# Choosing the first tile's experts in three parts, and gathering the first slots from two heads

**Trace summary.** How to read it: one execution, slowest core, us unless ns; L and a number is a source line. 1 busy time by engine, 2 the same in 40 slices (tenths; PEclk the granted TensorE clock), 3 DMA queues, 4 the chain that set the end, 5 groups by cost and what they waited for, 6 DMA issues and landing times. The chain is left out here.

```text
span 3533.0 us, 41784 instructions
## 1 busy us (share of the span) xinstructions
PE 2733.7 (77%) x15518; PEld 1227.3 (35%) x15518; DVE 2085.2 (59%) x4857; ACT 829.4 (23%) x1940; POOL 973.2 (28%) x868
## 2 busy tenths in 40 slices
PE   7999889998666556656589998999986575566654
PEld 4555656565211101111055456555642121011110
DVE  4975631167696676555469566311766957765554
ACT  1126730032322111111111266300322221111111
POOL 0000410013445444444200004000234454444442
PEclk9999999998866665565699999999987566656565
DMA  5231542339999999999942315423599999999997
GB/s 230 102 107 61 192 156 109 153 148 417 420 417 419 421 418 417 417 421 421 399 160 99 123 62 189 170 95 133 204 421 420 417 417 421 418 418 417 421 420 305
DMA packets 135067, 1022.30 MB, mean 289 GB/s; under 512 B 15296, under 2 KB 17024, under 8 KB 25292
## 3 DMA queue, kind: packets, MB, share of 16 engines
q0 software_dynamic: 110592, 805.36, 55.1%
q1 hardware_dynamic: 20400, 201.50, 14.9%
q10 hardware_dynamic: 3872, 12.78, 1.1%
HBM read 1015.48 MB, written 4.10 MB: 289 GB/s over the span
## 5 line engine op out<-in xcount | busy, mean ns | idle before, releaser
L2393 DVE CUSTOM_DVE_ANT_0 arena<-arena 128x1024 f32<-128x1024 f32 x768 | 927.5, 1225 | 555.7 <-DMA arena<-in_experts_dram,arena 552.1
L1980 POOL DMA_INDIRECT arena<-in_experts_dram,arena x768 | 866.4, 1128 | 1218.4 <-PE bank L2201 879.7
L2201 PE MATMUL bank<-arena 128*32 128x512 f32 x3072 | 648.7, 991 | 686.9 <-DVE arena L2405 686.9
L2024 ACT COPY arena<-bank 128x512 f32<-128x512 f32 x544 | 298.3, 593 | 962.4 <-PE bank L2123 936.9
L2201 PEld LDWEIGHTS bank<-arena 128*32 128x32 f32 x3072 | 110.1, 151 | 1118.0 <-DVE arena L2405 868.2
L2123 PE MATMUL bank<-hn,consts 32*32 32x512 f32 x2240 | 331.3, 763 | 0.0
L899 DVE SCALAR_TENSOR_TENSOR arena<-arena,vec 128x399 f32<-128x399 f32 (+1 forms) x576 | 315.5, 630 | 0.0
L1003 PE MATMUL bank<-hT,arena 128*128 128x384 f32 x896 | 293.1, 490 | 10.0 <-PEq L662 10.0
L1685 PE MATMUL bank<-hT,arena 128*128 128x384 f32 x768 | 255.7, 487 | 0.0
L1003 PEld LDWEIGHTS bank<-hT,arena 128*128 128x128 f32 x896 | 171.6, 192 | 129.4 <-issue 12.9
L1852 DVE TENSOR_TENSOR arena<-bank,arena 128x384 f32<-128x384 f32 x32 | 17.9, 558 | 299.9 <-PE bank L1685 299.9
(11 more groups left out here) (273 smaller groups left out, 2828.0 us busy)
## 6 DMA issues: line engine op xcount, KB each, us to landing
arena<-in_w_big_dram SPq DMA_DIRECT2D x84, 2048.0 KB, 9.3
arena<-sums_scratch ACTq DMA_DIRECT2D x24, 512.0 KB, 4.9
arena<-in_experts_dram,arena POOLq DMA_INDIRECT x768, 15.0
arena<-mod_scratch SPq DMA_DIRECT2D x8, 1024.0 KB, 12.7
arena<-in_w_uq_dram SPq DMA_DIRECT2D x6, 768.0 KB, 4.5
arena<-in_w_ukv_dram SPq DMA_DIRECT2D x2, 1024.0 KB, 4.8
arena<-in_h0T_dram SPq DMA_DIRECT2D x2, 1024.0 KB, 5.6
out_new_state_dram<-arena SPq DMA_DIRECT2D x8, 256.0 KB, 3.2
```

The lines of the kernel that those rows point to most:

```text
L1980: nc.gpsimd.indirect_dma_start(row(k), None, io["experts"], bass.IndirectOffsetOnAxis(ap=ei[:, t % 2, column(t, n):column(t, n) + 1], axis ...
L2024: K.took(nc.scalar.copy(spread_h[:, SPREAD_PLACES[place], c * 512:(c + 1) * 512], K.bank(name)[:, :]), name)
L2201: mm = nc.tensor.matmul(K.ps[ACC[c]][32 * a:32 * a + 32, :], Z[:, j % 2, a, 28 - 4 * r:60 - 4 * r], rw[:, D + c * 512:D + (c + 1) * 512], ...
L2393: nc.vector.tensor_tensor_reduce(out=U_rows, in0=U_rows, in1=spread_h[:, SPREAD_PLACES[spread_places()[n_use][0]], :], scale=1.0, scalar=0 ...
```

**Timings so far.**

| what | value |
|---|---|
| time, median of 3 runs | 3546.84 us (3540.75 to 3547.39) |
| the profiled execution: its own time | 3535.32 us |
| its span in the trace | 3533.0 us |
| TensorE busy | 2733.7 us (77%) |
| VectorE busy | 2085.2 us (59%) |
| ScalarE busy | 829.4 us (23%) |
| gathers (queue q0) | 805.36 MB, 55.1% of the DMA engines' span |
| gather issues | 768, median 15.0 us from issue to landing |
| mean granted TensorE clock | 0.803 of full speed |

**Task.**

```python
def peer(h, w_q, keys, u, v):          # h: tokens x 1024
    q = (hb @ w_q).reshape(PEER_BLOCK, PEER_HEADS, 2, PEER_DQ // 2)   # 8 heads
    s = jnp.einsum('thid,ikd->thik', q, keys)                         # 128 scores per head and half
    s1, i1 = lax.top_k(s[:, :, 0], 16)
    s2, i2 = lax.top_k(s[:, :, 1], 16)
    cand = (s1[..., :, None] + s2[..., None, :]).reshape(PEER_BLOCK, PEER_HEADS, 256)
    sc, ci = lax.top_k(cand, 16)
    e = (jnp.take_along_axis(i1, ci // 16, axis=-1) * 128
         + jnp.take_along_axis(i2, ci % 16, axis=-1))                 # 8 x 16 experts per token
    g = jax.nn.softmax(sc, axis=-1)
    act = jax.nn.gelu(jnp.einsum('thkd,td->thk', u[e], hb), approximate=False) * g
    return jnp.einsum('thk,thkd->td', act, v[e])
```

**Patch.** Tile 0's experts are chosen in three parts: heads 0-1 ahead of the gather, heads 2-3 and heads 4-7 between the first twelve batches. The slots follow: 32 from the first part, 32 from the second, 64 from the third. A part of two heads has one slot for each spread instead of two. The first part's permutation stands between two of the late output products instead of within the third query chunk, its exponentials ahead of ScalarE's three copies of those products, and the first product of the second query chunk alone is ahead of the first scores (before: two). Scores get smaller places of their own, a few buffers move, and ScalarE holds spreads back behind the gelu while a part is being placed.

```diff
         if step == "PS":
             G.add(("ps", 0, i), "act")
         if step == "PERM":
-            G.add(("perm", 0, 0), "dve")
+            G.add(("perm", 0, i), "dve")
         if step == "SPREAD":
             for c in range(2):
                 for u in i:
...
     yield "PQ0", 1
     yield "PS", 1
     yield "SPREAD", (0, 1, 2, 3)
-    for h, t in OUT_LATER:
+    yield "OUT", OUT_LATER[0]
+    yield "PERM", PARTS[0][1]
+    for h, t in OUT_LATER[1:]:
         yield "OUT", (h, t)
-    yield "PERM", 0
     yield "PQ0", 2
     yield "PS", 2
     yield "PQ0", 3
...
     yield "N2", 2
+PARTS = [(0, (0,)), (0, (1,)), (0, (2, 3)), (1, (0, 1, 2, 3)), (2, (0, 1, 2, 3))]
+PART_PIECES = 10
+
+
+def rounds(part):
+
+    return [part] if len(part) < 4 else [part[:2], part[2:]]
+
+
+def rounds_before(i):
+
+    return sum(len(rounds(part)) for _, part in PARTS[:i])
+
+
 def gather_order(t):
     out = []
-    for qs in [(0, 1), (2, 3)] if t == 0 else [(0, 1, 2, 3)]:
+    for qs in [part for x, part in PARTS if x == t]:
         turn = [(r, q) for r in range(8) for q in qs]
         out += [(*turn[(b + a) % len(turn)], a) for b in range(len(turn)) for a in range(4)]
     return out
...
 def column(t, n):
     r, q, a = gather_order(t)[n]
-    return 64 * (q // 2) + 8 * r + 4 * (q % 2) + a if t == 0 else 16 * r + 4 * q + a
+    qs = next(part for x, part in PARTS if x == t and q in part)
+    return 32 * qs[0] + 4 * len(qs) * r + 4 * (q - qs[0]) + a
 def spreads(t):
...
     return out
-PARTS = [(0, 0), (0, 1), (1, None), (2, None)]
-PART_PIECES = 10
 QUERIES = (1, 1, 2, 1, 2, 1, 2, 1, 2, 1, 1, 1)
 QUERY_ORDER = [8, 9, 10, 11, 12, 13, 14, 15, 0, 1, 2, 3, 4, 5, 6, 7]
 FIRST_TODO = len(QUERIES)
...
     for t in range(T):
         quads, first, last = spreads(t)
         assert [u for u in range(len(quads)) if first[u] < BATCH] == [0, 1, 2, 3]
-        placing = ["GATES", "PERM", "REST", "PLACE"]
-        todo = [("PIECE", 0, 1)] * PART_PIECES + [(what, 0, 1) for what in placing if what != "REST"] if t == 0 else []
+        placing = ["GATES", "PERM", "PLACE"]
+        todo = []
+        for x, part in PARTS[1:] if t == 0 else ():
+            if x == t:
+                todo += [("PIECE", t, part)] * PART_PIECES + [(what, t, part) for what in placing]
         own = len(todo)
         if t < T - 1:
             todo += [("SCORES", t + 1, c) for c in range(4)]
-            todo += [("PIECE", t + 1, None)] * (2 * PART_PIECES) + [(what, t + 1, None) for what in placing]
+            part = next(part for x, part in PARTS if x == t + 1)
+            todo += [("PIECE", t + 1, part)] * (2 * PART_PIECES) + [(what, t + 1, part) for what in placing]
         total, done = len(todo), 0
         def due(b):
...
 def gelu_first():
-    held = []
+    held, placing = [], False
     for step, t, i in expert_order():
-        if step == "PQ":
+        placing = step == "PERM" or placing and step != "PLACE"
+        if step == "PQ" or step == "SPREAD" and placing:
             held.append((step, t, i))
             continue
         yield step, t, i
...
     assert last_batch(ROW_G) < G_BATCHES
     qT0 = K.at(o + 2816, 16, P)
     qT1 = K.at(o + 4864, 16, 2 * P)
-    part_space = [[K.at(K.pool_n - 2 * D, D), K.hn[:, 0, :]]] + [[K.at(o + 9216, D), K.at(o + 10240, D)]] * 2
+    first_scores = [K.at(K.pool_n - 2 * D, 512), K.at(27688, 512), K.hn[:, 0, 0:512], K.hn[:, 0, 512:D]]
     spread_h = K.at(o + 13312, NH, D)
     merged = K.at(A_FREE, KD, TOK)
     gated = K.at(A_FREE + 3072, 2, 512)
...
     spare = {0: K.at(o + 11264, 2 * D), 1: K.at(K.pool_n - 2 * D, 2 * D), ROW_C: K.at(o + 2816, 2 * D),
              ROW_G: K.at(o + 768, 2 * D), ROW_E: K.at(o + 4864, 2 * D), ROW_S: K.at(o + 9216, 2 * D)}
     st = K.st
+
+    def score_space(t, qs):
+
+        if t == 0:
+            return first_scores[qs[0]] if len(qs) == 1 else K.hn[:, 0, :]
+        return K.at(o + 9216 + 512 * qs[0], 512 * len(qs))
     def row(k):
         if k in spare:
...
             pool.wait_ge(S["x_added"], 3)
             for t in range(T):
                 for n in range(SLOTS):
-                    if n == 0 or (t, n) == (0, SLOTS // 2):
-                        pool.wait_ge(S["routed"], 1 + PARTS.index((t, (1 if n else 0) if t == 0 else None)))
+                    for i, (x, part) in enumerate(PARTS):
+                        if x == t and n == 32 * part[0]:
+                            pool.wait_ge(S["routed"], 1 + i)
                     own = t * SLOTS + n
                     k = ROW_OF[own]
                     old = use_before(own)
...
             take_queries(1)
             take_scores(0, 1)
             take_spread(0, (0, 1, 2, 3))
+            soft(*PARTS[0])
             for i in range(3):
                 take_out(i)
-            soft(0, 0)
             take_queries(2)
             take_scores(0, 2)
             act.wait_ge(S["x_added"], 4)
...
             K.wait_bank(pe, ("ps", 0, 0))
             K.wait_bank(pe, ("pq0", 1))
             K.wait_weights(pe, ("big", W_PQ + 1))
-            queries(1, (0, 1))
+            queries(1, (0,))
             pe.wait_ge(S["key_loads"], 16)
             K.wait_taken(pe, ("pq0", 0))
             scores(0, 0, False)
-            queries(1, (2, 3))
+            queries(1, (1, 2, 3))
             K.wait_taken(pe, ("pq0", 1))
             scores(0, 1)
             spread_out(0, (0, 1, 2, 3))
-            for h, t in OUT_LATER:
+            out(*OUT_LATER[0])
+            permute(*PARTS[0])
+            for h, t in OUT_LATER[1:]:
                 out(h, t)
             K.wait_weights(pe, ("big", W_PQ + 2))
-            K.wait_bank(pe, ("perm", 0, 0))
             K.wait_bank(pe, ("pq0", 2))
-            queries(2, (0, 1))
-            permute(0, 0, False)
-            queries(2, (2, 3))
+            queries(2, (0, 1, 2, 3))
             K.wait_taken(pe, ("pq0", 2))
             scores(0, 2)
             K.wait_weights(pe, ("big", W_PQ + 3))
...
                 dve.wait_ge(S["dve_step"], k)
                 dve.wait_ge(S["dve_step"], steps(nc.vector.tensor_reduce(out[:, a:a + n], some, AX.X, ALU.add)))
-            def route(t, parts):
-                for part in parts:
-                    space = part_space[t][part]
-                    sv = space.rearrange("p (m n) -> p m n", m=8)
-                    cand = space.rearrange("p (h n) -> p h n", h=4)
+            def route(t, some):
+                for qs in rounds(some):
+                    space = score_space(t, qs)
+                    sv = space.rearrange("p (m n) -> p m n", m=4 * len(qs))
+                    cand = space.rearrange("p (h n) -> p h n", h=2 * len(qs))
                     hot = space.rearrange("p (n a) -> p n a", a=TOPK)
-                    ms = slice(8 * part, 8 * part + 8)
-                    if (t, part) == (0, 0):
-                        for c in range(2):
-                            K.wait_taken(dve, ("ps", t, c))
-                            yield from top16(sv[:, 4 * c:4 * c + 4, :], v1, x1, range(4 * c, 4 * c + 4))
-                            yield
-                    else:
-                        K.wait_taken(dve, ("ps", t, 2 * part + 1))
-                        yield from top16(sv, v1, x1, range(8 * part, 8 * part + 8))
+                    ms = slice(4 * qs[0], 4 * qs[-1] + 4)
+                    K.wait_taken(dve, ("ps", t, qs[-1]))
+                    yield from top16(sv, v1, x1, range(ms.start, ms.stop))
+                    yield
                     dve.wait_ge(S["dve_step"], steps(nc.vector.tensor_copy(f1[:, ms, :], x1[:, ms, :])))
                     yield
-                    heads = range(4 * part, 4 * part + 4)
+                    heads = range(2 * qs[0], 2 * qs[-1] + 2)
                     a, e = heads[0] * TOPK, (heads[-1] + 1) * TOPK
                     hs = slice(heads[0], heads[-1] + 1)
                     for h in heads:
...
             inverse(0)
             norm_apply_dve(K, dve, mrow, srow, (0,))
             added(2)
-            for _ in route(0, (0,)):
+            for _ in route(*PARTS[0]):
                 pass
-            gates(0, 0)
-            permuted(0, 0)
+            gates(*PARTS[0])
+            permuted(*PARTS[0])
             for i in range(3):
                 added_later(i)
             for t in (1, 2):
...
                     pieces = None
                 if step == "PIECE":
                     if pieces is None:
-                        pieces = route(t, (1,) if t == 0 else (0, 1))
+                        pieces = route(t, i)
                     next(pieces, None)
                 if step == "PLACE":
                     permuted(t, i)
```

More of the change, by code:

```diff
@@ L544, in h2 @@
     def h2(self, t):
-        return self.at(25600, D) if t == 0 else self.hn[:, t, :]
+        return self.at(25352, D) if t == 0 else self.hn[:, t, :]
     def place(self, chunk):
@@ L1912, in experts @@
     hf, lf = K.at(o2 + 1280, SLOTS), K.at(o2 + 1408, SLOTS)
-    e1, e2 = K.at(o2 + 1536, SLOTS), K.at(o2 + 1664, SLOTS)
```

(24 more changed lines are left out.)

**Effect.** Change in run time: +0.79%.

The changed kernel takes 3572.82 us (median of 4 runs, 3570.72 to 3576.86), the kernel before 3546.70 us (median of 4, 3540.75 to 3547.39). The ratio is 1.0079, with an interval of 1.0061 to 1.0096: slower by some 28 us by this ratio (26 us by the medians).

The account below looks back on a forecast made before the run. The prediction took each layer's expert phase to be bound by its gathers. A gain of 3 us and a loss of 4.5 us, in two layers, gave about +3 us: 3549 us, between 3535 and 3565 us.

Parts of the forecast that it names:

- That the gather sets the end, and that only idle DMA time can be won: Expert phase of each layer: bound by gathers, DMA share 1.01 at 418 GB/s; an earlier start gains only idle DMA time.
- That the gather still waits for the late output products, and starts 4.4 us sooner: Start of the gather: waits for ScalarE's third late output product; first gather near 766.5 us instead of 770.88 us.
- 764.3 us: Ahead of the gather: time at which ScalarE has taken the third late output product, 763.68 + 0.59 us.
- 1 us of wait: Ahead of the gather: estimated time that TensorE now waits for the shorter choice of experts, about 1 us.
- the 766.5 us: Start of the gather: forecast time of the first gather after the change, 4.4 us sooner.
- That this is worth 3 us a layer: Start of the gather: a weight load already fills part of the 4.4 us; gain near 3 us a layer, 6 us in all.
- That TensorE's added work would be nearly paid by its idle time and its clock: First 64 slots: 21 us more TensorE work over eleven batches, paid nearly evenly from idle time and the regained clock.
- That DMA idles for 4 to 5 us a layer, before slot 44: Early gather: TensorE releases the gather's rows some microseconds late, so DMA idles 4 to 5 us a layer before slot 44.

**Why the prediction was wrong.**

The cause of the 28 us: the change gives every slot (one gather of 128 expert rows) of the first 64 a spread of its own (the four tokens' h, laid on the slot's partitions), where two slots shared one. Each batch of four slots then needs four new spreads and has six places for them, so ScalarE can no longer copy all of them ahead of VectorE's dots, nor TensorE get past them: ScalarE's copies waited 14.9 us in all for places that VectorE still read in the first 190 us of the gather, and before the change not at all. What delays VectorE or ScalarE in a batch then delays TensorE's sums of the expert values, which free the row buffers, and the gather, which sets the end, runs dry. Sharing each spread between two slots again (half of them left out, so that half of these slots take their dots with other tokens' h) brought the time from 1.0079 to 1.0013 of the kernel before; that is the shared condition. Two delays met it:

- *The hold while the second part is placed.* While a part's experts are on their way to the slots, the changed kernel copies spreads only behind the gelu. So ScalarE held batch 7's spreads behind batch 6's gelu, TensorE stood 8.62 us, and 5.9 us of DMA were lost in 10 us (first layer; some 3 us at the same place in the second). Placing the part in the batch of its permutation, without a hold, took the ratio from 1.0079 to 1.0046, about 12 us. With the spreads shared as well, the same edit was worth 8 us (1.0013 to 0.9990). Whether the held spreads or the later start of slot 32 weighs more is open: the edit removes both; the trace has the rows of slots 33 and on free only at 876 us, behind the held spreads.
- *The third part's pieces, packed into batches 6 to 10.* With the part placed at once, two batches in a row in which VectorE chose experts for some 9 to 10 us in one go still left the gather without rows for 14.3 us, with a DMA share of 0.47 over 10 us. Spreading the same work over batches 6 to 12 took the ratio from 1.0046 to 1.0021, about 9 us.

What then remains, 0.2%, is as much as doubled spreads cost alone: put into the kernel before, with its two parts, they took 7 us (1.0020). In the changed kernel a part of it is a short stall behind the start, 1.8 us in the first layer: the first values come 27.8 us after the first gather, with the spreads shared 25.5 us and without that stall. The intervals of neighbouring steps touch at their ends, so each size is known to some 6 to 8 us; the order and the stalls in the traces are clear.

That it is the lost lead, more than the copies' own work, is in part argued: no kernel with doubled spreads and more places was run. For it speak two runs: the kernel before with four places instead of six, and no spread more, lost some 17 us (though in its later batches, where tile 1's experts are chosen), and the changed kernel with both delays lessened lost only 0.2%, with every copy still made.

The steps of the prediction:

- *That the gather sets the end, and that only idle DMA time can be won.* Right. The stage after the first 300 us of the gather moved 418 GB/s before and after. The Trainium skill, "Perfetto Trace Analysis", section Roofline, puts one core's 16 DMA engines at about 435 GB/s together; the 418 to 421 GB/s of the trace lie just under that.
- *That the gather still waits for the late output products, and starts 4.4 us sooner.* Right for the first layer with 4.5 us, half of it in the second with 2.3 us. Its terms add up to less: 764.3 us and 1 us of wait leave 1.2 us of the 766.5 us unexplained. Counted from the start of the stage, the last output product came 1.8 us later than before, and the gather 0.3 us behind it.
- *That this is worth 3 us a layer.* Too much: with the spreads shared and the part placed at once, it gained 0.1% (0.01 to 0.2%), 3 us for both layers; 1.7 us of idle DMA behind the third part's choosing are still in the first layer of that trace. The weight loads ahead of the gather also came later. The first memset of the stage to the first gather took 70.8 us at a DMA share of 0.24 before (17 us of transfers) and 66.3 us at 0.17 after (11 us): 6 us of weight loads were only moved behind the start. In the run with the spreads shared and the part placed at once the gather itself, first to last, took 5.7 and 6.1 us longer than before.
- *That TensorE's added work would be nearly paid by its idle time and its clock.* Nearly right for the batches themselves: a batch with one query product took 9.1 us (9.55 by the prediction's terms), one with two 12.6 us, and the wait for banks was 1.4 us. The values that took 3.64 us behind an idle wait of 6.64 us now take 1.92 us, at a granted clock of 1.00 (2.4 GHz) instead of 0.50 (1.2 GHz). The Trainium skill, "TensorE: Matmul & The Clock Gate", Part 1, says that "the default state is throttled, and activity releases the throttle". The trace agrees. How much of this reached the end was not measured.
- *That DMA idles for 4 to 5 us a layer, before slot 44.* This step failed: DMA was idle for about 12 us a layer in the first 300 us of the gather. The gather was 11 and 8 us behind the kernel before at slot 44, counted from its first slot, and 27 and 26 us at slot 64. From the first memset to the last gather, the stage took 1060.5 and 1058.2 us instead of 1043.0 and 1041.5 us, 17 us more a layer (in two executions that lie 42 us apart, more than the 28 us by all runs). The loss was reckoned from TensorE's busy time alone, in average batches. That ScalarE and VectorE, each in order, stand in the same chain, and that the new hold in the order of ScalarE and the packed pieces make single batches far longer than the average, was not followed. The forecast of 3549 us had a range up to 3565 us, 8 us under the measured time.

**What to carry to other kernels.**

Before doubling a small step in a pipeline, count its places: the new items of one batch against the buffers tell whether the producer keeps its lead, and without a lead a long piece on another in-order engine can reach what sets the end. A wait that a change adds to the order of an engine belongs in the sum with the longest time that it can last, and work that is "hidden" between batches with its longest run, not its mean. A transfer that starts earlier gains only if no other transfer is moved behind its start.

**What was not expected of the hardware.**

Nothing new of the chip itself. That three changes of order, with the same arithmetic, lie 25 us apart (3572.8, 3558.6 and 3548.0 us), while the engines' busy shares stay within 2 points, is the case's own lesson.
